# First two token tiles in shared weight order, one more mixer block stored from its slot, and store before load on SyncE

## The diff under test

The GLU's weight blocks and tiles are walked in pairs (tile, block): (0,0), (1,0), (0,1), (1,1), (0,2), (0,3), (1,2), (1,3), and from the third tile on block by block as before. The first tile and block are loaded and used in quarters, the second tile and block in halves; the load of the second tile waits for the first quarters, that of the second block for the second ones. A tile's buffer is reloaded when the tile that held it has used all four blocks. The fourth mixer block (S30 + 3) moves from BACKGROUND to STORED. On SyncE the store of a block is placed ahead of the load that is issued at the same use. The other functions follow with renamed steps and the new numbering (GLU_AT); those parts of the diff are left out.

```diff
@@ -42,6 +42,11 @@
 FO = (2, 3, 4, 5, 6, 7, 0, 1)
 
 
+GLU_PAIRS = [(0, 0), (1, 0), (0, 1), (1, 1), (0, 2), (0, 3), (1, 2), (1, 3)]
+GLU_PAIRS += [(k, m) for k in range(2, 8) for m in range(4)]
+GLU_AT = {(k, 2 * m + j): 2 * n + j for n, (k, m) in enumerate(GLU_PAIRS) for j in range(2)}
+
+
 
 
 def weight_uses():
@@ -59,9 +64,9 @@
-BACKGROUND = {b: 0 for b in list(range(A0, A0 + 6)) + list(range(S30, S30 + 4))}
-
-STORED = {b: 0 for b in list(range(S30 + 4, A0)) + list(range(UP0, UP0 + 4))}
+BACKGROUND = {b: 0 for b in list(range(A0, A0 + 6)) + list(range(S30, S30 + 3))}
+
+STORED = {b: 0 for b in list(range(S30 + 3, A0)) + list(range(UP0, UP0 + 4))}
 STORED.update({b: 1 for b in range(UP0 + 4, DN0 + 4)})
 STORED.update({b: 2 for b in range(DN0 + 4, NBLK)})
 
@@ -148,11 +153,9 @@
 
     do("prologue")
     do("convert", A0)
-    for k in range(8):
-        if k == 0:
-            do("first_pair")
-        for j in range(2 if k == 0 else 0, 8):
-            do("glu", k, j)
+    for k, m in GLU_PAIRS:
+        do("glu_pair", k, m)
+        for j in (2 * m, 2 * m + 1):
             if FO[k] == 0:
                 do("glu_halo", j)
             if k == 6 and j in (1, 2, 3):
@@ -161,9 +164,12 @@
                 conv(0, (j - 5) // 2)
             if k == 7 and j % 2 == 1:
                 conv(0, 2 + j // 2)
+        if m < 3:
+            continue
         if k + 2 < 8:
             do("x_load_first", k + 2)
-            for blk in ((A0 + 1, A0 + 2), (A0 + 3, A0 + 4), (A0 + 5, S30), (S30 + 1,), (S30 + 2,), (S30 + 3,))[k]:
+        if k < 6:
+            for blk in ((A0 + 1, A0 + 2), (A0 + 3, A0 + 4), (A0 + 5, S30), (S30 + 1,), (S30 + 2,), ())[k]:
                 do("convert", blk)
         if k == 6:
             do("weights_ahead")
@@ -559,29 +565,35 @@
                 w.wait_ge(uses[n].sem, uses[n].value)
                 slot[0] = uses[n].slot
 
-            def first_pair():
-                x = xbf[0]
-                b = [(bank("val", j), bank("gate", j)) for j in range(2)]
-                w.wait_ge(x0a_in, 16)
-                w.wait_ge(w0a_in, 16)
-                for j in range(2):
-                    for which in range(2):
-                        sums(b[j][which][:, :], [(wB(j, kc, which), x[:, kc, :]) for kc in range(4)], stop=False)
-                w.wait_ge(xb_in[0], 16)
-                w.wait_ge(glu_w_in[0], 16)
+            def glu_pair(k, m):
+                x = xbf[k % 2]
+                landed = [((xb_in[k % 2], 16 * (k // 2 + 1)), (glu_w_in[m], 16))]
+                if (k, m) == (0, 0):
+                    landed = [((first_in[q], 32),) for q in range(3)] + landed
+                elif (k, m) == (1, 0):
+                    landed = [((first_in[0], 48),)] + landed
+                elif (k, m) == (0, 1):
+                    landed = [((first_in[1], 48),)] + landed
+                n, step = GLU_AT[k, 2 * m], 8 // len(landed)
+                if len(landed) > 1:
+                    b = {(j, which): bank(("val", "gate")[which], n + j) for j in range(2) for which in range(2)}
+                    for p, waits in enumerate(landed):
+                        for sem_, value in waits:
+                            w.wait_ge(sem_, value)
+                        for j in range(2):
+                            for which, done in ((0, val_mm), (1, gate_mm)):
+                                mm = sums(b[j, which][:, :], [(wB(2 * m + j, kc, which), x[:, kc, :])
+                                                              for kc in range(p * step, p * step + step)],
+                                          start=p == 0, stop=p == len(landed) - 1)
+                                if p == len(landed) - 1:
+                                    mm.then_inc(done, 1)
+                    return
+                for sem_, value in landed[0]:
+                    w.wait_ge(sem_, value)
                 for j in range(2):
                     for which, done in ((0, val_mm), (1, gate_mm)):
-                        sums(b[j][which][:, :], [(wB(j, kc, which), x[:, kc, :]) for kc in range(4, 8)],
-                             start=False).then_inc(done, 1)
-
-            def glu(k, j):
-                x = xbf[k % 2]
-                w.wait_ge(xb_in[k % 2], 16 * (k // 2 + 1))
-                w.wait_ge(glu_w_in[j // 2], 16)
-                b = bank("val", 8 * k + j)
-                sums(b[:, :], [(wB(j, kc, 0), x[:, kc, :]) for kc in range(8)]).then_inc(val_mm, 1)
-                b = bank("gate", 8 * k + j)
-                sums(b[:, :], [(wB(j, kc, 1), x[:, kc, :]) for kc in range(8)]).then_inc(gate_mm, 1)
+                        b = bank(("val", "gate")[which], n + j)
+                        sums(b[:, :], [(wB(2 * m + j, kc, which), x[:, kc, :]) for kc in range(8)]).then_inc(done, 1)
 
             def glu_halo(j):
                 w.wait_ge(xh_in, 16)
...
@@ -1185,13 +1197,19 @@
             w = Waits(e)
 
             def prologue():
-                e.dma_start(out=xbf[0][:, 0:4, :], in_=xblk[2, :, 0:4, :]).then_inc(x0a_in, 16)
-                e.dma_start(out=hB[0][:, 0:2048], in_=wblk[0, :, 0:2048]).then_inc(w0a_in, 16)
-                e.dma_start(out=xbf[0][:, 4:8, :], in_=xblk[2, :, 4:8, :]).then_inc(xb_in[0], 16)
-                e.dma_start(out=hB[0][:, 2048:4096], in_=wblk[0, :, 2048:4096]).then_inc(glu_w_in[0], 16)
-                for m in range(1, 4):
+                for q in range(4):
+                    x_done, w_done = (first_in[q], first_in[q]) if q < 3 else (xb_in[0], glu_w_in[0])
+                    c, o = slice(2 * q, 2 * q + 2), slice(1024 * q, 1024 * q + 1024)
+                    e.dma_start(out=xbf[0][:, c, :], in_=xblk[FO[0], :, c, :]).then_inc(x_done, 16)
+                    e.dma_start(out=hB[0][:, o], in_=wblk[0, :, o]).then_inc(w_done, 16)
+                w.wait_ge(first_in[0], 32)
+                e.dma_start(out=xbf[1][:, 0:4, :], in_=xblk[FO[1], :, 0:4, :]).then_inc(first_in[0], 16)
+                e.dma_start(out=xbf[1][:, 4:8, :], in_=xblk[FO[1], :, 4:8, :]).then_inc(xb_in[1], 16)
+                w.wait_ge(first_in[1], 32)
+                e.dma_start(out=hB[1][:, 0:2048], in_=wblk[1, :, 0:2048]).then_inc(first_in[1], 16)
+                e.dma_start(out=hB[1][:, 2048:4096], in_=wblk[1, :, 2048:4096]).then_inc(glu_w_in[1], 16)
+                for m in range(2, 4):
                     e.dma_start(out=hB[m], in_=wblk[m]).then_inc(glu_w_in[m], 16)
-                e.dma_start(out=xbf[1][:], in_=xblk[3]).then_inc(xb_in[1], 16)
                 e.dma_start(out=xhbf[:], in_=xh).then_inc(xh_in, 16)
                 e.memset(ones[:], 1.0 / D).then_inc(ones_set, 1)
 
@@ -1201,7 +1219,7 @@
                 e.dma_start(out=wbf[blk], in_=wblk[blk]).then_inc(done, 16)
 
             def x_load_first(k):
-                w.wait_ge(gate_mm, 8 * (k - 1))
+                w.wait_ge(gate_mm, GLU_AT[k - 2, 7] + 1)
                 e.dma_start(out=xbf[k % 2][:], in_=xblk[FO[k]]).then_inc(xb_in[k % 2], 16)
 
             def x_load(i):
...
@@ -1360,19 +1378,19 @@
 
             def use_weights(n):
                 q = uses[n]
-                if n + NS - 1 < len(uses):
-                    load(n + NS - 1)
                 if q.stored:
                     w.wait_ge(q.sem, q.value)
                     w.wait_ge(copied(q.blk)[0], copied(q.blk)[1] - 16)
                     e.dma_start(out=wbf[q.blk], in_=wsl[q.slot][:]).then_inc(copied(q.blk)[0], 16)
+                if n + NS - 1 < len(uses):
+                    load(n + NS - 1)
 
             def half_out(e_, hf):
                 c = slice(hf * H, hf * H + H)
```

More of the change, by code:

```diff
@@ L372, in build_nc @@
         xh_in = sem("x_halo_in")
-        x0a_in, w0a_in = sem("x0_first_half_in"), sem("w0_first_half_in")
         glu_w_in = wct[0:4]
+        first_in = sems("first_quarters_in", 2) + [wct[4]]
         xf_in = sems("x_again_in", 8)
@@ L407, in build_nc @@
         uses = []
-        count_ld, count_ct, times = [0] * NS, [16 * (k < 4) for k in range(NS)], {}
+        count_ld, count_ct, times = [0] * NS, [16, 16, 16, 16, 32], {}
         for n, (blk, i, half) in enumerate(weight_uses()):
@@ L454, in stored_u0 @@
         def stored_u0(tile, j):
-            m = 8 * FO.index(tile) + j
+            m = GLU_AT[FO.index(tile), j]
             return u0_out[m % 24], 16 * (m // 24 + 1)
@@ L708, in down_half @@
                 sums(b[:, 0:H], pairs[20:], start=False).then_inc(half_mm, 1)
-            walk(dict(use_weights=use_weights, first_pair=first_pair, glu=glu, glu_halo=glu_halo, conv=conv,
+            walk(dict(use_weights=use_weights, glu_pair=glu_pair, glu_halo=glu_halo, conv=conv,
                       lnc_stats=lnc_stats, ln1_stats=ln1_stats, ln2_stats=ln2_stats, half_stats=half_stats,
@@ L737, in glu @@
             def glu(k, j):
-                m = 8 * k + j
+                m = GLU_AT[k, j]
                 w.wait_ge(gate_mm, m + 1)
@@ L742, in glu, with glu_pair @@
                              scale=0.5).then_inc(glu_tanh, 1)
```

(20 more changed lines are left out.)

## What the kernel has to compute

```python
p = x @ w_in              # columns: B_a | C_a | v_a | val_b | gate_b | g_a | g_b
y_a = (B_a * conv3_causal(C_a * v_a)) @ w_out_a
u   = conv31_causal(val_b * sigmoid(gate_b)) + bias        # the GLU, then the long convolution
y_b = silu(layernorm(u)) @ w_out_b
mix = (sigmoid(g_a) * y_a + sigmoid(g_b) * y_b) @ w_o
x1  = layernorm(alpha * x + mix)
out = layernorm(alpha * x1 + relu(x1 @ w_up)**2 @ w_down)  # w_up 1024 x 4096
```

## The kernel as it stood

| what | before |
|---|---|
| time, median of 3 runs (lowest to highest) | 2387.88 us (2194.48 to 2505.93) |
| profiled execution, its own time | 2190.7 us |
| span of the slowest core (all: 2174.5 to 2189.2) | 2189.2 us |
| TensorE busy | 2110.6 us, 96% |
| VectorE, ScalarE, GpSimd busy | 1060.5, 908.6, 645.8 us |
| TensorE's waits for DMA: GLU weights, wsl from fp32, wsl from wbf | 16.8, 16.3, 7.7 us |
| DMA busy share at 370 to 390, 390 to 410, 410 to 430, 430 to 450 us | 0.79, 0.77, 1.02, 1.03 |
| granted clock at 20 to 30, 410 to 430, 430 to 450 us | 0.83, 0.90, 0.84 |

### One profiled run, no edit

The page is one execution under the profiler, slowest core; times in us unless marked ns, Lnnn a source line. Parts: engine busy times, 40 slices in busy tenths (PEclk is TensorE's granted clock), DMA queues, the critical chain, the costliest instruction groups (busy, mean ns, idle before and its releaser), DMA issues.

```text
span 2189.2 us, 33633 instructions; the slowest of 8 cores (2174.5 to 2189.2 us)
## 1 busy us (share of the span) xinstructions
PE 2110.6 (96%) x11370; PEld 982.0 (45%) x11570; DVE 1060.5 (48%) x1453; ACT 908.6 (42%) x1442; POOL 645.8 (30%) x542
## 2 busy tenths in 40 slices
PE   6999999889999989999999999999999999999997
PEld 2444444334444434444444444444444444444456
DVE  2221363822356023732567547853686367743604
ACT  1111232354336514464335533562347334652473
POOL 1000040514414043505432234404450444040232
PEclk9999999999999999999999999999999999999999
DMA  9997859899767996677867667675768666646476
GB/s 158 140 157 134 206 146 213 210 210 175 220 198 186 211 230 192 196 201 162 268 199 183 188 194 210 177 193 178 204 174 215 180 189 181 180 143 183 147 214 207
DMA packets 114889, 413.40 MB, mean 189 GB/s; under 512 B 14624, under 2 KB 61984, under 8 KB 74784
## 3 DMA queue, kind: packets, MB, share of 16 engines
q1 hardware_dynamic: 90576, 310.49, 49.4%
q0 software_dynamic: 13776, 81.86, 23.1%
q10 hardware_dynamic: 10368, 18.88, 2.5%
HBM read 432.15 MB, written 58.79 MB: 224 GB/s over the span
## 4 chain that ended last, share of the span: by engine, by line
PE 80%; DMA 13%; issue 2%; DVE 2%; ACT 2%; POOL 1%; SPq 0%; ACTq 0%; DVEq 0%; POOLq 0%
PE ps L555 75%; DMA wbf<-wsl 6%; PE ps L603 4%; DMA wsl<-wblk 4%; DMA h<-wblk 1%; DMA u0d<-cvb 1%; DMA wsl<-wbf 1%; DMA apre<-xblk 1%; DVE sgt L1038 1%; POOL u L1246 0%; ACT tA L862 0%; POOL u L1243 0%; PE ps L613 0%; ACT res L820 0%; SPq L1336 0%
## 5 line engine op out<-in xcount | busy, mean ns | idle before, releaser
L555 PE MATMUL ps<-xbf,wsl 128*128 128x512 bf16 x2565 | 580.0, 380 | 14.1 <-DMA wsl<-wbf 7.7
L555 PE MATMUL ps<-bx,wsl 128*128 128x512 bf16 x2508 | 563.8, 380 | 12.4 <-DMA wsl<-wblk 6.1
L555 PE MATMUL ps<-h,wsl 128*128 128x512 bf16 (+1 forms) x2709 | 543.5, 360 | 13.2 <-DMA wsl<-wblk 10.2
L555 PEld LDWEIGHTS ps<-xbf,wsl 128*128 128x128 bf16 x2624 | 255.1, 98 | 319.4 <-issue 18.9
L555 PEld LDWEIGHTS ps<-h,wsl 128*128 128x128 bf16 x2752 | 269.3, 98 | 283.5 <-issue 15.4
L555 PEld LDWEIGHTS ps<-bx,wsl 128*128 128x128 bf16 x2560 | 249.7, 98 | 314.7 <-issue 18.4
L555 PE MATMUL ps<-xbf,h 128*128 128x512 bf16 x1001 | 224.2, 383 | 18.5 <-DMA h<-wblk 16.8
L1243 POOL TENSOR_TENSOR u<-u,mu 128x512 f32<-128x512 f32 x64 | 90.9, 1421 | 409.5 <-ACT mu L777 409.3
L990 DVE SCALAR_TENSOR_TENSOR u<-un,cwn_s,u 128x512 f32<-128x512 bf16 x224 | 192.5, 860 | 29.9 <-ACT u L760 9.2
L862 ACT ACTIVATE tA<-ps 128x512 f32<-128x512 f32 x256 | 151.5, 592 | 111.6 <-PE ps L555 85.9
L1055 DVE TENSOR_TENSOR tA<-ps,tA 128x512 f32<-128x512 f32 x128 | 87.0, 688 | 207.6 <-PE ps L555 188.9
(11 more groups left out here) (101 smaller groups left out, 1738.8 us busy)
## 6 DMA issues: line engine op xcount, KB each, us to landing
wsl<-wbf SPq DMA_DIRECT2D x226, 1024.0 KB, 6.3
wsl<-wblk POOLq DMA_DIRECT2D x38, 1024.0 KB, 16.8
rep<-u0d SPq DMA_DIRECT2D x256, 135.0 KB, 4.7
wbf<-wsl SPq DMA_DIRECT2D x22, 1024.0 KB, 21.6
yblk<-res ACTq DMA_DIRECT2D x56, 256.0 KB, 4.4
xbf<-xblk POOLq DMA_DIRECT2D x13, 1024.0 KB, 14.0
wbf<-wblk POOLq DMA_DIRECT2D x10, 1024.0 KB, 23.9
xft<-xblk POOLq DMA_DIRECT2D x32, 256.0 KB, 7.8
```

Source lines behind the costliest of these rows:

```text
L555: m = e.matmul(out, lhsT=l, rhs=r, start=start and k == 0, stop=stop and k == len(pairs) - 1)
```

## Expected

TensorE was taken to bound the kernel, busy for 2110.6 of 2189.2 us. From 2190.7 us, gains of 6, 5 and 2 us and a cost of 1 us gave about 2179 us, range 2162 to 2198 us.

## On the chip

About level: a run takes 0.3% less time than it did.

| | before | after |
|---|---|---|
| median of 14 timed runs (lowest to highest) | 2198.14 us (2193.39 to 2505.93) | 2191.35 us (2188.73 to 2596.03) |
| ratio, with its 95% interval | | 0.997 [0.9961, 0.9979] |
| profiled execution, span of the slowest core | 2189.2 us | 2190.0 us |

The change makes the kernel 0.3% faster, some 6.6 us of 2198; 11.7 us had been forecast, 0.5%. A second measurement on another chip, among the experiments, gave 0.9983 [0.9972, 0.9994]. The two profiled executions are single ones and don't show the difference: the one of before was quicker than each of its timed runs.

What follows compares the result with a forecast made beforehand.

Steps and rivals of the forecast that it cites:

- The paired start: GLU's first tiles and weight blocks, walked in pairs with quartered first loads: 6 us gain, of 20 us lost there before.
- with quarters the first matmul should run near 8 us: Kernel's beginning: loading the first tile and block in quarters starts the first matmul near 8 us, against 12.89 us before.
- the middle: SyncE's stores and loads around 410 to 481 us: store first removes some 10 us, half is kept, 5 us gain.
- the next wait: TensorE's wait of 6.14 us before 481.09 us: it grows when TensorE comes sooner, leaving 5 us of some 10.
- The reason given for the gain: SyncE's queue: with the store first, each store runs a block earlier, where the DMA has room (share 0.77 to 0.79).
- The later passes: Passes later in the kernel: 2 us of weight waits should be won.
- The block: Fourth mixer block: trades a background conversion for an fp32 load and a store, at 1 us of cost.
- The way to slower: Third tile's activations, asked for only some 14 us before use: a late load loses the gain and 8 us more, 2199 us.
- The sum: Whole kernel: 2190.7 - 6 - 5 - 2 + 1 = about 2179 us.

## Afterwards

### Why the prediction was right in its direction and wrong about the start

**The main cause.** All of the gain comes from SyncE's store going ahead of its next load: put into the old kernel alone it gave a ratio of 0.9974 [0.9951, 0.9997], 5.8 us in the mean of the cores' spans. The weight loads that TensorE had stood 7.72 us for are then issued from 397.24 us on, not at 416.43 us. The paired start, which was to bring 6 us, cost time: with it taken out of the changed kernel, the cores' mean fell from 2180.7 to 2177.0 us, and put into the old kernel alone it raised the mean from 2182.6 to 2186.4 us. The fourth mixer block costs nothing beside the new order (2177.0 us with it, 2176.8 us without).

**The step that failed: "with quarters the first matmul should run near 8 us", and the 6 us of gain put on the start.** In the slowest core the first matmul ran at 11.71 us, against 12.89 us before. In the mean of the eight cores the first quarter landed at 12.1 us, where the first half had landed at 13.4 us, and the last quarter at 22.4 us, where the second half had landed at 20.3 us. At the first convolution norm, near 275 us, the start had gained 1.8 and 2.4 us in two executions (275.5 and 274.9 us against 277.3 us without it), and none of it reached the end: TensorE's waits for fp32 weight blocks came to 23.5 and 19.7 us in these two, and to 15.4 us without the start (mean of the cores). The quarters are the larger part of this: with the first loads in halves and all else of the change kept, the cores' mean was 2175.9 us, 4.8 us better than with quarters, ratio to before 0.9959 [0.9944, 0.9974]. That kernel had more at the first norm too (273.0 against 274.9 us).

**A lead is worth what the next full stretch leaves of it.** The prediction gave back half in the middle because the DMA is full there, but nothing of the start. The kernel with halves is 4.3 us ahead, at the first convolution norm, of the one without the start (273.0 against 277.3 us), and 5.3 us at the second; it loses 2.3 us of this up to 567 us and 2.6 us between 748 and 815 us, so that 0.4 us is left at the last norm, and the timed runs show 1.1 us. TensorE's waits for fp32 blocks there end between 530 and 560 us and between 750 and 810 us; the DMA's share is 0.99 to 1.03 from 520 to 550 us and from 740 to 800 us (mean of the cores). That the full DMA is the reason was read from the traces and is not shown; no run with fewer bytes was made.

**The middle came out near its 5 us, but by two errors that offset each other.** Store first was to remove some 10 us, and half was to be lost again because the next wait would grow. With the store alone moved, the lead over the old kernel rose from 1.3 us at the first convolution norm, ahead of any store, to 9.2 us at the second (506.9 against 516.1 us), so some 7.9 us were removed. Hardly any was lost again: 8.5 us were left at the last norm of that trace, and 5.8 us show in the timed means. The next wait did not grow; between 396 and 516 us TensorE waited 4.5 us for fp32 blocks, against 4.9 us before (mean of the cores). The reason given for the gain holds: at 330 to 400 us the DMA's share rose from 0.88 to 0.99, and at 400 to 430 us it fell from 0.93 to 0.85, since one or two weight loads and, on most cores, a store more are issued ahead of 400 us.

**The later passes** were to save 2 us. With the store alone moved, the stretch from the third convolution norm to the second output norm took 65.6 us against 66.1 us, and the rest to the last norm 1352.1 us against 1352.0 us. **The block** was put at 1 us of cost: 1.7 us alone, where it lengthens SyncE's queue of stores and loads, 0.2 us with the new order. It also took away a wait of up to 4.1 us for the convolution's inputs, which had not been foreseen.

**The way to slower**, a late third tile, did not occur: its activations landed some 10 us after they were asked for at 61 us.

**The sum**: 6, 5 and 2 us of gain and 1 us of cost were forecast. Taken one after the other, the parts measured 5.8 us of gain for the order, 0.2 us of cost for the block on top of it and 3.7 us of cost for the start on top of both, in the cores' mean; their 1.9 us of gain must come near the whole, 2.0 us (2182.7 to 2180.7), since each part starts where the last one ended. Each alone in the old kernel they come to 5.8 us of gain and 1.7 and 3.8 us of cost, 0.3 us of gain in all; the block's cost goes when the store goes first. The slowest core gained more, with 0.9983 [0.9972, 0.9994] there and 0.997 [0.9961, 0.9979] in the first measurement on another chip; why the two chips differ stays open.

### What to carry to other kernels

Before a lead is counted, look for the next stretch in which the DMA's share is near 1.0 and the bottleneck engine waits for loads. In this kernel what only arrived earlier there was largely lost (4.3 us became 0.4 us), and what came from moving stores and loads ahead of that stretch was kept (8.5 of 9.2 us). In a queue that both stores and loads, put the store, which waits for nothing new, ahead of the load that waits for an older store. Finer first transfers need a look at when the last of them lands, not only the first. To say that two kernels wait at the same place, match the instructions and not the times: here two waits of 6 us that ended at 481.09 us before and at 477.49 us after were one weight block apart in the program.

### What the runs showed of the hardware that was not expected

- Four quarters (8 transfers with 2 KB packets) landed later as a whole than two halves: the last of them at 21.9 to 22.4 us in three executions, the second half at 19.7 to 20.4 us in seven (mean of 8 cores). The first quarter landed at 11.8 to 12.1 us, only some 1.4 us ahead of the first half (13.2 to 13.4 us).
- 1024 packets of 2 KB (counted in the trace) moved by GpSimd's queue in the first 50 us spread the sixteen landings of fp32 loads 450 us later: 11.5 to 14.9 us in all four executions with them, 5.2 to 7.8 us in the six without, whether they were the first loads or two later blocks. The same two blocks in as many transfers of 8 KB packets did not (7.8 us). Size and number of the packets were not told apart. Why early packets matter so late stays open; the trace doesn't tell which engine is the late one.
